# Neighbourhood attention of layer 1 by 16-column query tiles that score 32 of 64 columns, with bias, sign and minimum in one VectorE instruction

### What is the reference?

```python
q_l, k_l, v_l = na_qkv(p_lat); q_c, k_c, v_c = na_qkv(p_ctx)
...
c0 = jnp.clip(w - kw // 2, 0, GRID_W - kw)              # kw = 16, GRID_W = 64
col_ok = (w[None, :] >= c0[:, None]) & (w[None, :] < c0[:, None] + kw)
s_win = jnp.einsum('brwhd,brkchd->bhrwkc', qg, k_band).astype(F32) * scale
bias = rpb[:, row_off[:, None, :, None], col_off[None, :, None, :]].astype(F32)
s_win = jnp.where(col_ok[:, None, :], s_win + bias, -jnp.inf)
s_ctx = jnp.einsum('brwhd,bthd->bhrwt', qg, k_ctx).astype(F32) * scale
p = jax.nn.softmax(jnp.concatenate([s_win.reshape(B, H, rows, GRID_W, n_win), s_ctx], -1), axis=-1)
...
o = (jnp.einsum('bhrwkc,brkchd->brwhd', p_win, v_band)
     + jnp.einsum('bhrwt,bthd->brwhd', p[..., n_win:], v_ctx))
```

### What does the change do?

A query tile becomes 16 columns by 8 rows, so that its keys lie in two bands of 16 columns by 8 rows (32 of the 64 columns), and a pair scores 256 latent and 256 context keys into one bank. The scale moves into the evacuation of the queries. One tensor_tensor_reduce adds the bias, turns the sign and takes the minimum; for the context half, the bias is a block of zeros. The bias of every tile and band is brought into a table in DRAM by 80 copies on the weight queue early in the program, and loaded from there, the first two head pairs' during the projections. GpSimd copies the projections' input into band order for the values. The attention has three row buffers, looks two pairs ahead, and alternates its output bank. The core of the diff:

```diff
+        def scaled(evacuate, scale):
+            dst = evacuate.dst
+
+            def go(eng, bk):
+                src = bk[:, 0:S_LAT].rearrange("p (r i w) -> p r i w", r=dst.shape[1], i=dst.shape[2])
+                if eng is nc.scalar:
+                    return nc.scalar.activation(dst, src, ACT.Copy, scale=scale)
+                return nc.vector.tensor_scalar(dst, src, scale, None, ALU.mult)
...
+            chunks.append((n_chunks[0], make_band_bias, None, None))
...
-        TZ = [A(at, 16 * GRID) for at in (16384, 17408, 23040, 24064)]
-        NROW = [A(18432, TOK), A(19200, TOK), A(21504, TOK), A(22272, TOK)]
-        NPT = A(19968, 2 * NT, P)
+        NBAND = 2 * P
+        NROW = [A(16384 + 512 * i, 512) for i in range(6)]
+        NPT = A(19456, 8, P)
+        TZ_ZERO, TZ_AT = 20480, (20736, 22784)
+        TZ = [A(at, 2, LT * NBAND) for at in TZ_AT]
+        BAND_DRAM = nc.dram_tensor("band_bias_dram", (NA_H, 2 * LT, 16, 16 * 16), F32, kind="Internal").ap()
+
+        def band(ap, g):
+
+            v = ap.rearrange("p (r b c) -> p r b c", r=ROWS, c=8)
+            return v[:, :, 0:8:7, :] if g == 0 else v[:, :, 2 * g - 1:2 * g + 1, :]
+
+        def bands_of(i):
+
+            return (i, (i + 1) % LT)
+
+        def make_band_bias(sp):
+
+            for i in range(LT):
+                for s, g in enumerate(bands_of(i)):
+                    parts = ((0, 8, 0), (GRID - 8, GRID, 8)) if g == 0 else ((16 * g - 8, 16 * g + 8, 0),)
+                    for h in range(NA_H):
+                        src = t["rpb_tables"][16 * i:16 * (i + 1), h, :].rearrange("w (k c) -> w k c", c=GRID)
+                        dst = BAND_DRAM[h, 2 * i + s].rearrange("w (k c) -> w k c", c=16)
+                        for a, b_, to in parts:
+                            sp.dma_start(dst[:, :, to:to + b_ - a], src[:, :, a:b_]).then_inc(bias_made, 16)
+
+        N_MADE = NA_H * (2 * LT + 2)
+
+        def load_band_bias(hp):
+
+            for r in range(ROWS):
+                src = BAND_DRAM[2 * hp:2 * hp + 2, :, :, (ROWS - 1 - r) * 16:(2 * ROWS - 1 - r) * 16].rearrange("h a w k -> w (h a) k")
+                dst = TZ[hp % 2][16 * r:16 * (r + 1), :, :].rearrange("p h (a k) -> p (h a) k", k=P)
+                nc.gpsimd.dma_start(dst, src).then_inc(bias_in[hp % 2], 16)
...
         def na_projections():
             w = t["odd_w_in"]
-            jobs = weights_to_features(w[:, 0:HW], HW, lambda f, a, b: NQ[:, f, a - S_CTX:b - S_CTX], LAT)
+            UT = A(0, KB, TOK)
+            jobs = weights_to_features(w[:, 0:HW], HW, lambda f, a, b: NQ[:, f, :].rearrange("p (i r w) -> p r i w", i=LT, r=ROWS), LAT)
+            jobs = [(idx, products, scaled(evacuate, NA_SCALE)) for idx, products, evacuate in jobs]
+            UTB = A(16384, KB, S_LAT)
             jobs += weights_to_features(w[:, HW:2 * HW], HW, lambda f, a, b: NK[:, f, a:b], ALL)
-            jobs += weights_to_tokens(w[:, 2 * HW:3 * HW], HW, lambda tl, a, b: NV[:, tl, a:b], range(NT))
-            project("na_projections", jobs, pool=residual_of_layer_1)
+
+            def tokens(tl, k):
+                if tl < CT:
+                    return UT[:, k, tl * P:(tl + 1) * P]
+                nc.tensor.wait_ge(banded, 1)
+                return UTB[:, k, (tl - CT) * P:(tl - CT + 1) * P]
+
+            jobs += weights_to_tokens(w[:, 2 * HW:3 * HW], HW, lambda tl, a, b: NV[:, tl, a:b], range(NT), tokens)
+
+            def pool():
+                for k in range(KB):
+                    for g in range(LT):
+                        src = band(UT[:, k, S_CTX:TOK], g)
+                        dst = UTB[:, k, g * P:(g + 1) * P].rearrange("p (r b c) -> p r b c", r=ROWS, b=2)
+                        po(nc.gpsimd.tensor_copy(dst, src))
+                po.settle()
+                nc.gpsimd.drain().then_inc(banded, 1)
+                residual_of_layer_1()
+                po.settle()
+                nc.gpsimd.memset(A(TZ_ZERO, NBAND), 0.0)
+                nc.gpsimd.wait_ge(bias_made, 16 * N_MADE)
+                for hp in range(2):
+                    load_band_bias(hp)
+
+            project("na_projections", jobs, pool=pool)
...
-                        rr = slice(NA_D * e, NA_D * (e + 1))
-                        return nc.tensor.matmul(bk, NQ[rr, hp, q], NK[rr, hp, (slice(S_CTX, TOK), slice(0, S_CTX))[n]],
-                                                start=True, stop=True)
-
-                    def bias(e, hp=hp, off=off):
-                        tz = 2 * (hp % 2) + e
-                        return TZ[tz][:, off * GRID:(off + ROWS) * GRID], (bias_in[tz], 16 * (hp // 2 + 1))
-
-                    pairs.append(dict(
-                        keys=[S_LAT, S_CTX], main=None, tail=tail, bias=bias, together=True,
-                        v=lambda j, e, hp=hp: NV[:, (CT + j) % NT, (2 * hp + e) * NA_D:(2 * hp + e + 1) * NA_D],
-                        out=[(slice(NA_D * e, NA_D * (e + 1)), slice(0, P)) for e in range(2)],
-                        dst=(MIXN[:, hp, q], lambda bk: bk[:, 0:P])))
-            n_at = calls["at"]
+            pairs = [(hp, i) for hp in range(NA_H // 2) for i in range(LT)]
+            np_ = len(pairs)
+            b = base("at", 2 * np_)
+            bp = b // 2
...
+            def scores(p, e):
+                return bank[2 * (p % 2) + e]
+
+            def row(p, e):
+                return NROW[2 * (p % 3) + e]
+
+            def stat(p, e):
+                return MX[:, 2 * (p % 3) + e, :]
+
+            def half(e):
+                return slice(NA_D * e, NA_D * (e + 1))
+
+            def queries(x, i):
+                return x[:, i * P:(i + 1) * P]
+
+            def bias(p, e):
+                hp, i = pairs[p]
+                span = TZ_AT[hp % 2] + e * LT * NBAND + i * NBAND - TZ_ZERO
+                return arena[:, TZ_ZERO:TZ_ZERO + 2 * span].rearrange("p (a s) -> p a s", a=2)[:, :, 0:NBAND]
+
+            def pe():
+                def front(p):
+                    hp, i = pairs[p]
+                    if p >= 2:
+                        nc.tensor.wait_ge(at_neg, b + 2 * (p - 2) + 2)
+                    for s, g in enumerate(bands_of(i)):
+                        for e in range(2):
+                            nc.tensor.matmul(scores(p, e)[:, S_CTX + s * P:S_CTX + (s + 1) * P], queries(NQ[half(e), hp, :], i),
+                                             band(NK[half(e), hp, S_CTX:TOK], g), start=True, stop=True)
+                    for e in range(2):
+                        nc.tensor.matmul(scores(p, e)[:, 0:S_CTX], queries(NQ[half(e), hp, :], i), NK[half(e), hp, 0:S_CTX],
+                                         start=True, stop=True).then_inc(at_s, 1)
...
+                def values(p):
+                    hp, i = pairs[p]
+                    tiles = list(range(CT)) + [CT + g for g in bands_of(i)]
+                    nc.tensor.wait_ge(at_pt, bp + p + 1)
+                    if p >= 2:
+                        nc.tensor.wait_ge(at_oc, bp + p - 1)
+                    for j, tl in enumerate(tiles):
+                        for e in range(2):
+                            h = 2 * hp + e
+                            mm = nc.tensor.matmul(bank[6 + p % 2][half(e), 0:P], NV[:, tl, h * NA_D:(h + 1) * NA_D], NPT[:, 4 * e + j, :],
+                                                  start=j == 0, stop=j == 3)
+                    mm.then_inc(at_o, 1)
...
+                def exps(p):
+                    for e in range(2):
+                        r, m = row(p, e), stat(p, e)
+                        nc.scalar.wait_ge(at_neg, b + 2 * p + e + 1)
+                        nc.scalar.activation(r, r, ACT.Exp, bias=m[:, 0:1], scale=-1.0, accum_out=m[:, 1:2]).then_inc(at_exp, 1)
+
+                def turned(p):
+                    nc.scalar.wait_ge(at_t, bp + p + 1)
+                    if p:
+                        nc.scalar.wait_ge(at_o, bp + p)
+                    for e in range(2):
+                        ins = nc.scalar.activation(NPT[:, 4 * e:4 * e + 4, :], bank[4 + e][:, :], ACT.Copy)
+                    ins.then_inc(at_pt, 1)
...
+                def maxima(p):
+                    hp, i = pairs[p]
+                    if i == 0:
+                        nc.vector.wait_ge(bias_in[hp % 2], 16 * ROWS * (hp // 2 + 1))
+                    for e in range(2):
+                        r, m = row(p, e), stat(p, e)
+                        nc.vector.wait_ge(at_s, b + 2 * p + e + 1)
+                        if p >= 3:
+                            nc.vector.wait_ge(at_t, bp + p - 2)
+                        nc.vector.tensor_tensor_reduce(r.rearrange("p (a s) -> p a s", a=2), scores(p, e)[:, :].rearrange("p (a s) -> p a s", a=2),
+                                                       bias(p, e), -1.0, -NEG, ALU.add, ALU.min, m[:, 0:1]).then_inc(at_neg, 1)
+
+                def normed(p):
+                    for e in range(2):
+                        r, m = row(p, e), stat(p, e)
```

(146 more changed lines are left out.)

### What does the profiler show before the change?

How to read it: one execution, slowest core, us unless ns; L and a number is a source line. 1 busy time by engine, 2 the same in 40 slices (tenths; PEclk the granted TensorE clock), 3 DMA queues, 4 the chain that set the end, 5 groups by cost and what they waited for, 6 DMA issues and landing times.

```text
span 2700.8 us, 38910 instructions
## 1 busy us (share of the span) xinstructions
PE 2287.8 (85%) x16421; PEld 1222.4 (45%) x16421; DVE 891.7 (33%) x2126; ACT 461.7 (17%) x995; POOL 251.9 (9%) x264
## 2 busy tenths in 40 slices
PE   4789999788896799999998697799667769888896
PEld 2446556677775223332332375557556622222221
DVE  1035244577635122212222206600365422111123
ACT  1214113212311000000000104503342100000000
POOL 0000000123200511011101200000100030000000
PEclk9899999888897799999999799999778879999998
DMA  7100453000133499999998311021103459999995
GB/s 268 56 32 1 175 191 142 17 3 3 72 117 133 188 389 390 368 375 369 374 379 306 119 58 64 15 62 47 47 3 141 187 221 409 410 410 410 410 409 227
DMA packets 165704, 540.15 MB, mean 200 GB/s; under 512 B 14576, under 2 KB 49840, under 8 KB 159152
## 3 DMA queue, kind: packets, MB, share of 16 engines
q1 hardware_dynamic: 149920, 492.99, 47.4%
q0 software_dynamic: 7008, 24.12, 3.2%
q10 hardware_dynamic: 8624, 20.80, 2.1%
HBM read 519.53 MB, written 18.35 MB: 199 GB/s over the span
## 4 chain that ended last, share of the span: by engine, by line
PE 44%; DMA 7%; DVE 6%; SPq 5%; issue 4%; ACT 3%; POOL 0%; ACTq 0%; DVEq 0%; POOLq 0%
PE bank L470 7%; SPq L2492 5%; DMA arena<-in_moe_w_up_dram 4%; PE bank L2637 4%; PE bank L2670 4%; PE bank L2651 4%; PE bank L500 4%; PE bank L2646 4%; PE bank L2707 3%; PE bank L2678 2%; PE bank L2221 2%; PE bank L2594 2%; PE bank L2619 1%; DVE small L791 1%; PE bank L2607 1%
## 5 line engine op out<-in xcount | busy, mean ns | idle before, releaser
L470 PE MATMUL bank<-arena,ring 128*128 128x384 f32 (+1 forms) x704 | 246.2, 513 | 10.3 <-DVEq L3072 7.5
L470 PEld LDWEIGHTS bank<-arena,ring 128*128 128x128 f32 x704 | 135.2, 193 | 120.8 <-issue 34.3
L2884 DVE TENSOR_TENSOR arena<-arena,bank 128x512 f32<-128x512 f32 x32 | 21.9, 686 | 426.1 <-PE bank L2655 302.6
L461 DVE COPY arena<-bank 128x384 f32<-128x384 f32 (+2 forms) x50 | 26.7, 534 | 358.8 <-PE bank L470 232.8
L2221 PE MATMUL bank<-ring,arena 128*128 128x256 f32 x640 | 140.7, 382 | 1.1 <-DVEq L3072 1.1
L2707 PE MATMUL bank<-arena 128*64 128x512 f32 x512 | 127.7, 608 | 7.1 <-ACT arena L2783 6.5
L2776 ACT ACTIVATE arena<-bank 128x512 f32<-128x512 f32 x32 | 19.1, 597 | 669.9 <-PE bank L2607 402.4
L2221 PEld LDWEIGHTS bank<-ring,arena 128*128 128x128 f32 x640 | 122.1, 192 | 18.2 <-DVEq L3072 1.6
L881 PE MATMUL bank<-arena,ring 128*128 128x384 f32 x384 | 127.1, 489 | 0.6 <-DVEq L3072 0.6
L500 PE MATMUL bank<-ring,arena 128*128 128x256 f32 x512 | 110.8, 379 | 0.0
L2842 DVE TENSOR_TENSOR X<-X,bank 128x512 f32<-128x512 f32 x64 | 44.0, 687 | 189.8 <-PE bank L2594 189.8
(11 more groups left out here) (391 smaller groups left out, 3507.7 us busy)
## 6 DMA issues: line engine op xcount, KB each, us to landing
ring<-in_moe_w_gate_dram SPq DMA_DIRECT2D x91, 1024.0 KB, 16.4
ring<-in_moe_w_up_dram SPq DMA_DIRECT2D x91, 1024.0 KB, 15.2
arena<-in_moe_w_down_dram SPq DMA_DIRECT2D x85, 1024.0 KB, 18.3
ring<-in_w_mod_dram SPq DMA_DIRECT2D x48, 1024.0 KB, 7.0
ring<-in_moe_w_down_dram SPq DMA_DIRECT2D x43, 1024.0 KB, 10.9
arena<-in_moe_w_gate_dram SPq DMA_DIRECT2D x37, 1024.0 KB, 16.1
arena<-in_moe_w_up_dram SPq DMA_DIRECT2D x37, 1024.0 KB, 14.4
ring<-in_odd_w_in_dram SPq DMA_DIRECT2D x16, 1024.0 KB, 5.5
```

Source lines behind the costliest of these rows:

```text
L470: mm = nc.tensor.matmul(bk[:, 0:b_ - a], lhs(k), rhs(k, a, b_), start=k == 0, stop=k == kb - 1)
```

### What were the times without the change?

| | |
|---|---|
| time, median of 3 runs | 2704.97 us (2704.96 to 2709.87) |
| span of the profiled execution | 2700.8 us |
| TensorE busy | 2287.8 us (85%) |
| VectorE busy | 891.7 us (33%) |
| ScalarE busy | 461.7 us (17%) |
| GpSimd busy | 251.9 us (9%) |
| window 1640 to 1738 us: PE, DVE, ACT busy | 71.72, 82.16, 63.17 of 98.00 us |

### What was expected?

VectorE was taken to bound the old round; the new one was put at 3.7 us with engines near each other. 34 us from rounds plus 4 to 5 from bias, less new fill, made 39: 2666 us, range 2655 to 2684.

### Did it help?

Faster: a run takes 1.8% less time than it did.

| | before | after |
|---|---|---|
| time, median of 4 runs each | 2706.09 us (2704.96 to 2709.87) | 2653.95 us (2652.90 to 2659.83) |
| ratio after to before | | 0.9815, 95% interval 0.9801 to 0.9830 |
| profiled span | 2700.8 us | 2658.0 us |
| attention of layer 1 | 108.46 us | 58.99 us |
| one of its 16 rounds | 5.86 us | 3.29 us |

A forecast was written before the change was run, and what follows sets the result against it.

The forecast's parts named there:

- That VectorE bounded the old round: Layer 1 attention, old round of 5.86 us: biased copies, maxima and normalisations 4.5 us, small operations and output copy most of the rest.
- That the new round would be set by eviction, values and transposes: Layer 1 attention after the change: eviction to values to transposes to next eviction takes 3.2 us, with gaps 3.5.
- a round was forecast at 3.7 us: Layer 1 attention: each of 16 rounds falls from 5.86 to 3.7 us, saving 16 x 2.15, or 34 us.
- 3.5 us for the chain: New round: two evictions at 0.59, two thirds of 1.53 us of values, as long for transposes: 3.2, with gaps 3.5.
- come out near each other: New round: the engines' times are close, so 3.7 us a round was expected.
- VectorE, taken at 3.4 us: New round: two fused instructions at 0.75, two normalisations at 0.45, two reciprocals and the copy, with gaps 3.4 us.
- the sum of 39 us: Whole saving: 34 us from 16 rounds, plus 4 to 5 us from the earlier bias, less the new fill.
- The share of the bias table: Start of layer 1 attention: bias arrives during the projections instead of a 6.5 us idle; 4 to 5 us more saved.
- The wait for the later head pairs' bias: Layer 1 attention: bias of the two later head pairs has about 15 us to land, may be waited for a few us.
- the 214 us of the forecast: 80 DRAM copies, about 20,000 pieces, priced from a 10.7 us load of 1,024; expected to hide in queues idle 480 to 720.
- The forecast way to a slower kernel: Weight queue: copies cost over twice 214 us, hold weight loads behind them, give 2780 us; slower by over 0.2% had chance 0.06.
- Later phases start earlier: Stages after layer 1 attention: should only start earlier; no size given.

### Why the kernel became faster by more than forecast

The main cause: a round of the attention, the work on two heads and one tile of 128 queries, fell from 5.86 to 3.29 us, because the change took work both from VectorE, the fullest engine of the old round, and from the chain behind it: transposes of the probabilities by TensorE, their eviction from PSUM by ScalarE, and the products with the values. Neither half does it. With the fused instruction alone (bias, sign and minimum in one VectorE instruction), on the wide tiles of two grid rows, VectorE had room (4.11 us busy) but the transposes, evictions and value products of 12 blocks held the round at 4.77 us, and the kernel took 2686.2 us. With the narrow tiles and all the rest but the fused instruction in two, the eight blocks could have gone in 3.29 us, but VectorE, busy 96% of the time, held the round at 4.02 us, and the kernel took 2666.9 us. With both it takes 2654.0 us. The attention lost 49.5 us: 16 x 2.57 = 41.1 us by the round, 5.05 us at the start, where the first biased score now comes 1.85 us after the last projection evacuation starts instead of 6.90, and 3.3 us in the first and last rounds.

Point by point:

- That VectorE bounded the old round was right in the main: it was busy 26.36 of 30 us there. But the chain that ended last also ran through ScalarE's exponential, evictions and copy of the context scores, and VectorE waited 0.38 us of a round for that copy. Every run of the experiments lacks the copy, so what it cost by itself is not shown.
- That the new round would be set by eviction, values and transposes was right, and was tested: leaving out the context scores took some 0.57 us of other work a round from TensorE, left the round at 3.30 us and put a wait of 0.53 us before the values; halving the eviction then brought it to 2.87 us.
- The size was too large, and this is the step that failed: a round was forecast at 3.7 us and took 3.29. The 3.7 were 3.5 us for the chain, and 0.2 more because three engines "come out near each other". The chain is 1.09 + 1.09 + 1.04 + 0.06 = 3.28 us. The gaps are 0.06 us, not 0.3, and the two evictions overlap (1.09 together, not 1.18). The surcharge did not come: TensorE did come out near, at 97% of the round, and the round is still the chain to 0.01 us. VectorE, taken at 3.4 us, needs 2.63, with the fused instruction at 0.69 instead of 0.75, the second of a pair starting 0.61 us after the first, and the small gaps over-counted. 16 x 0.41 is 6.6 us of the 10.5 us by which the sum of 39 us fell short of the stage's 49.5.
- The share of the bias table, which is now loaded during the projections, was near: 5.05 us against 4 to 5 forecast. The shorter first and last rounds, 3.3 us, were not counted at all. In the old trace the late table cost more than VectorE's wait for it: TensorE stood idle for 8.53 us, the granted clock was 0.50 when work came again, and the next scores took 2.93 us instead of 1.56. How much of the 3.3 us this was is not shown.
- The wait for the later head pairs' bias did not come: VectorE's waits ahead of the fused instruction are all for scores.
- The 80 copies that build the bias table in DRAM were off the path, as forecast, but cost 55 us of the queue and not the 214 us of the forecast. That figure took the landing time of one load as if loads came one after another; these are issued every 0.69 us, land 2.3 us after their issue, and overlap. The forecast way to a slower kernel, weights held up behind the copies, did not open: those weights are first used 256 us after the copies end.
- Later phases start earlier, as forecast. The measured median of 2653.95 us lies 12 us under the forecast of 2666 and 1 us under the low end of its range. The stage accounts for 10.5 us of this; the rest is within the few us by which runs of one kernel differ.

The deeper look-ahead, part of the change, is not a cause: with one pair ahead the round is 3.30 us. What the third row buffer and the alternating output bank are worth was not tested alone.

### What carries over to other kernels?

Before a loop over several engines is changed, work out two numbers: the busy time of the fullest engine, and the longest cycle of dependent steps, through single buffers and through an engine's order. The round was never less than the larger of both here, and at most 0.15 us above it; a change to one shows only down to the other, and either half alone stopped at 4.02 or 4.77 us. The fullest engine need not be the bound: VectorE at 88% of the old round shared its cycle with ScalarE. When that cycle has been added up from rows, add the gaps that the old trace shows and no allowance for near ties: TensorE at 97% did not lengthen it.

### What did the runs show of the hardware?

The addition, the change of sign, the minimum and the write of the row took 688 ns over 512 columns with scores in PSUM, no more than the biased copy without a minimum (687 ns); reading out the minimum shows as a further 83 ns, which overlaps: the next such instruction starts 0.61 us after the one before. A bias operand laid out as two far blocks of 256 columns, one of them zeros, cost nothing that shows: with a bias of 512 columns in one block, on the old tiles, the same instruction took 691 ns.

TensorE can be busy 97% of a stage and still not be its limit: without the context scores it was busy 23.96 of 30 us, at the same round.
